# A float32 two-block model: order of copies and weight sums around the first fast tile

**Profile.** How to read it: one execution, slowest core, us unless ns; L and a number is a source line. 1 busy time by engine, 2 the same in 40 slices (tenths; PEclk the granted TensorE clock), 3 DMA queues, 4 the chain that set the end, 5 groups by cost and what they waited for, 6 DMA issues and landing times. The chain is left out here.

```text
span 1970.5 us, 38279 instructions
## 1 busy us (share of the span) xinstructions
PE 1915.8 (97%) x13945; PEld 1760.5 (89%) x13945; DVE 1453.4 (74%) x1940; ACT 1025.2 (52%) x1695; POOL 878.2 (45%) x521
## 2 busy tenths in 40 slices
PE   8999999999999999999999999999999999999998
PEld 8999999997779899989989998987775778999898
DVE  5977787785456987777798778777666548877876
ACT  5566654525224566664556666445245435666643
POOL 3454444634335455543635555244441044555433
PEclk9999999999999999999999999999999999999999
DMA  6233334322312233334323333343311022333332
GB/s 176 65 106 97 97 87 115 86 57 75 108 57 62 86 107 106 101 91 117 88 75 107 106 106 107 86 118 101 73 51 43 2 85 76 107 106 104 99 86 86
DMA packets 344605, 178.05 MB, mean 90 GB/s; under 512 B 18715, under 2 KB 340118, under 8 KB 344494
## 3 DMA queue, kind: packets, MB, share of 16 engines
q1 hardware_dynamic: 342640, 175.46, 31.4%
q10 hardware_dynamic: 1854, 1.07, 0.2%
HBM read 174.42 MB, written 2.10 MB: 90 GB/s over the span
## 5 line engine op out<-in xcount | busy, mean ns | idle before, releaser
L3399 PE MATMUL ps<-xop,whi 128*128 128x256 f32 (+1 forms) x4032 | 724.6, 282 | 14.1 <-ACT wa L845 7.8
L3399 PEld LDWEIGHTS ps<-xop,whi 128*128 128x128 f32 x4032 | 622.5, 189 | 16.8 <-POOL wlo L595 8.5
L3399 PE MATMUL ps<-xop,wlo 128*128 128x256 f32 (+1 forms) x2016 | 568.8, 282 | 0.0
L536 POOL TENSOR_TENSOR wlo<-raw,whi 128x1024 fp32r<-128x1024 f32 x94 | 234.0, 2498 | 382.4 <-ACT whi L697 372.3
L595 POOL TENSOR_TENSOR wlo<-raw,whi 128x512 fp32r<-128x512 f32 x212 | 292.4, 1383 | 219.4 <-ACT whi L827 219.4
L3399 PEld LDWEIGHTS ps<-xop,wlo 128*128 128x128 f32 x2016 | 380.2, 189 | 0.0
L827 ACT ACTIVATE whi<-stage 128x512 fp32r<-128x512 f32 x216 | 136.6, 632 | 208.6 <-DVE stage L1933 130.9
L3337 PE MATMUL ps<-xop,whi 128*128 128x256 f32 (+1 forms) x896 | 215.4, 284 | 12.3 <-DVE hT L2123 7.5
L3076 PE MATMUL ps<-xhi,whi 128*128 128x512 f32 (+2 forms) x624 | 211.7, 369 | 1.7 <-DVE xlo L1829 1.5
L3076 PE MATMUL ps<-xlo,whi 128*128 128x512 f32 (+2 forms) x624 | 205.2, 358 | 0.0
L3076 PE MATMUL ps<-xhi,wlo 128*128 128x512 f32 (+2 forms) x624 | 204.7, 357 | 0.0
(11 more groups left out here) (463 smaller groups left out, 4001.3 us busy)
## 6 DMA issues: line engine op xcount, KB each, us to landing
raw<-in_ffn_w_in SPq DMA_DIRECT2D x88, 512.0 KB, 3.8
raw<-in_ffn_w_gate SPq DMA_DIRECT2D x44, 512.0 KB, 3.8
raw<-in_ffn_w_up SPq DMA_DIRECT2D x44, 512.0 KB, 3.9
raw<-in_ffn_w_out SPq DMA_DIRECT2D x32, 512.0 KB, 4.4
raw<-in_ffn_w_down SPq DMA_DIRECT2D x32, 512.0 KB, 4.4
raw<-in_a_w_in SPq DMA_DIRECT2D x24, 512.0 KB, 4.0
raw<-in_w_in SPq DMA_DIRECT2D x19, 512.0 KB, 3.9
raw<-in_ffn_w_out SPq DMA_DIRECT2D x16, 384.0 KB, 3.5
```

The costliest lines, as they stand in the source:

```text
L536: pool.tensor_tensor(wlo[:, u % SLOTS, :], raw[:, u % SLOTS, :], whi[:, u % SLOTS, :].bitcast(F32), ALU.subtract).then_inc(lo_done, 1)
L3399: ins = pe.matmul(ps[:, bank_, 0:h], w[l][:, k * P:(k + 1) * P], x[r][:, k * h:(k + 1) * h], start=start and k == 0 and q == 0, stop=k == ...
```

**Old kernel.**

| what | before |
| --- | --- |
| time, median of 3 runs | 1976.89 us |
| the profiled execution's own time | 1972.32 us |
| its span | 1970.5 us |
| granted TensorE clock, mean | 0.993 |
| busy PE / DVE / ACT / GpSimd | 97% / 74% / 52% / 45% |
| matmuls of the fast tiles (L3399) | 6048, 724.6 + 568.8 us busy |
| idle of PE before them (high part) | 14.1 us |

**Computes.**

```
def swiglu(x, w_in, w_out):
    gu = x @ w_in
    return (silu(gu[..., :D_FF]) * gu[..., D_FF:]) @ w_out

h = h + 0.5 * rmsnorm(swiglu(rmsnorm(h, ..), ffn_w_in[0], ffn_w_out[0]), ..)   # 528 tokens
h = h + rmsnorm(mlstm_mixer(rmsnorm(h, ..), ..), ..)
h = h + 0.5 * rmsnorm(swiglu(rmsnorm(h, ..), ffn_w_in[1], ffn_w_out[1]), ..)   # 512 tokens from here
h = h[:, 16:]
h = h + 0.5 * ((silu(n1 @ w_gate) * (n1 @ w_up)) @ w_down)      # n1 = rms_norm(h)
h = h + concat(mla_group(..), retention_group(..)) @ w_o
h = h + 0.5 * ((silu(n2 @ w_gate) * (n2 @ w_up)) @ w_down)      # n2 = rms_norm(h)
return rms_norm(h, final_norm)
```

**Modification.** In the first fast tile of each layer ACT copies M5 and M6 right after the high part of S3, before it takes up the next tile's blocks; in later tiles nothing moves. DVE makes S3 of the first tile before the low parts of S2 and S4 instead of behind them, and the low part of the sixth token operand (that of S3) before `conv_up(3)` instead of behind it. No instruction is added or left out.

```
@@ act_ffn, body(st)
             hi_sum(st, "S3", "M7")
+            if first:
+                keep(st, "M5", m5_of(n), d, None)
+                keep(st, "M6", kept(n)[:, 1, :], a, None)
             if not last:
                 keep_a21(nxt)
                 hi_a11(nxt)
             else:
                 hid_hi(0, 4)
-            keep(st, "M5", m5_of(n), d, None if first else done(i, "c22", before(st)))
+            if not first:
+                keep(st, "M5", m5_of(n), d, done(i, "c22", before(st)))
             if not last:
                 hi_sum(nxt, "S1", "M5")
...
             hi(st, "A22", raw_blocks(i, c)["A22"], "M4")
-            keep(st, "M6", kept(n)[:, 1, :], a, None)
+            if not first:
+                keep(st, "M6", kept(n)[:, 1, :], a, None)
@@ dve_ffn
         s2(start)
         s4(start)
+        s3(start)
         lo(start, "S2")
         x_lo(4, 5)
         lo(start, "S4")
-        s3(start)
+        x_lo(5, 6)
         conv_up(3)
-        x_lo(5, 6)
         body(start)
```

**Estimate beforehand.** The prediction took VectorE's chain up to M4 of each first fast tile as the bound: collisions of 0.4, 1.1, 1.1 and 0.4 us sum to +3.0, less a little for TensorE's earlier start, giving 1979.5 us, range 1975.5 to 1983.0.

**After the run.** About level: a run takes 0.20% more time than it did.

The changed kernel takes 1978.8 us (median of 22 runs, 1969.95 to 1983.69) against 1972.27 us for the kernel before in 22 runs (1968.64 to 1980.18). The ratio on record, 1.0020 with an interval of 1.0010 to 1.0029, makes it slower by about 3.9 us; the two medians differ by 6.5 us and the two means by 4.3 (1974.03 and 1978.37), and the text goes by the ratio. The 1976.89 us shown ahead of the prediction was the median of three runs in the upper part of that spread. The profiled execution of the changed kernel took 1978.84 us.

A forecast was written before the change was run, and what follows sets the result against it.

The forecast's parts named there:

- The waits move and are not won: First fast tiles: closing 13.3 us of gaps brings TensorE up to 3 us earlier to M4, where it waits for VectorE.
- VectorE's chain gets longer by collisions with GpSimd: First fast tiles: colliding low parts add 0.4 us in layers one and four, 1.1 in two and three; +3.0 us.
- No change that counts: Whole kernel: 1979.5 us, within 0.2% of the time before, chance 0.60.
- VectorE's +3.0 us: First fast tiles, all four layers: the sum of the added VectorE collisions with GpSimd, 0.15%.
- the step of +2.6 us: Whole kernel, from 1976.89 to 1979.5 us: VectorE's +3.0 us less a little for TensorE's earlier start.
- most of the 13.3 us would be won: Rival, first fast tiles: VectorE falls one turn less behind, near 1966 us; faster by over 0.2% had chance 0.12.
- The slow side's account: Rival: every layer loses 1.1 us and M3 waits for S4's low part, +5 us, 1982; slower by over 0.2%: 0.28.

**Why the prediction was right in kind and short of one cause.**

**Main cause of the measured outcome.** The change took away TensorE's waits for ACT's copies in the first fast tile of each layer, but TensorE there runs level with VectorE, whose last step before M4 (`corner`) became later. (A fast tile is seven products, M1 to M7; M4 of the first tile runs behind M1 and M5 of the second and needs `corner`, an addition that VectorE makes after its work on the second tile's weights.) So the waits were moved to M4, gathered into one of 2.69 to 2.71 us in each of the four layers, and M4 started later than before: by the longer VectorE chain, 2.5 us in all, and behind the gathered wait TensorE more often ran at half clock, 1.7 us a time. The kernel got slower by 0.20% (interval 0.10% to 0.29%), about 3.9 us.

**The waits move and are not won: right.** The prediction said that up to 3 us a layer would come back in front of M4, because VectorE's `corner` and its next instruction, the low part of the weight sum S2, end only just in time. The changed kernel's trace has four waits for `corner`, 10.8 us, where 7.8 us of waits for copies stood. With ACT's part of the change alone the kernel took 1971.43 us, 0.9991 of the kernel before (0.9977 to 1.0005): nothing won, and 1.68 to 1.75 us of wait in front of each of the four M4. And with 1.2 us taken out of VectorE's chain (the low part of one token operand set to zero), M4's wait fell by those 1.2 us, from 2.69 to 1.47, and the kernel took 0.9970 of the time before. VectorE sets M4's start.

**VectorE's chain gets longer by collisions with GpSimd: right, a little too large.** The forecast was 0.4, 1.1, 1.1 and 0.4 us in the four layers, 3.0 in all; measured were 0.21, 0.94, 0.92 and 0.40, 2.5. The trace shows the two engines taking turns: the low part of the weight sum S4, which took VectorE 0.68 us before, took 1.78 beside one of GpSimd's, and a token low part takes 2.31 beside GpSimd, in both kernels, and 1.21 with GpSimd idle. The Trainium skill says of this, on the page SBUF — State Buffer, section "SBUF: two separate sides", that VectorE and GpSimd share a pair of ports under an exclusive lock, taken also by a VectorE instruction with two SBUF inputs, and that the one that comes second waits for the other's whole instruction. The trace agrees in size: 1.78 and 2.31 us are each 1.1 us over the time alone, and a low part of GpSimd's that goes first lasts 1.28 us.

**"No change that counts": the step that fell short.** The prediction called the result no change, with VectorE's +3.0 us as the whole price, and put nothing down for TensorE's clock. The measured 0.20% lies on the border of 0.2% that it drew, so the time alone does not decide between its "no change" and "slower"; the term for the clock is what was missing. In the trace of the changed kernel TensorE ran at 1.2 instead of 2.4 GHz for about 3.4 us behind M4's wait in three of four layers (three matmuls in 0.64 us instead of 0.36), and in a second trace of it, taken with a hold of GpSimd elsewhere, in three of four again. The two matching traces of the kernel before have such stretches in one layer and in two, one of these twice as long, so four in all. That is one stretch more per execution, 1.7 us; with the chain's 2.5 us it makes 4.2, against 3.9 measured. Counts from two traces each are few. Over the runs (56 before, 22 after) the mean granted clock is 0.9936 before and 0.9928 after the change, which is 1.6 us, and with the hold 0.9952 and 0.9934, which is 3.6 of 4.3 us: the clock has a share in both, but how the loss divides between clock and chain is known only to a microsecond or two. That the clock can be won back rests on a run: with 18 useless matmuls put ahead of M4's wait in each layer, which then was 0.54 to 0.98 us, VectorE's chain stayed as long as in the changed kernel, the clock stayed full in all four layers, and the kernel took 0.9993 of the time before (0.9979 to 1.0008) instead of 1.0020. That is about 5 us for three stretches of 1.7, and the mean clock of its runs, 0.9947, accounts for 3.7 of them; whether the event told below came less often in these runs was not counted. With VectorE's new order alone, TensorE waited 3.5 to 3.9 us in a single place in three layers, lost clock in those three and kept it in the fourth behind 2.06 us, and the kernel took 1.0027 of the time before.

The Trainium skill, on the page TensorE: Matmul & The Clock Gate, section "Part 1: The HAM clock gate", says that the clock has two levels and that a monitor of how busy TensorE has lately been chooses between them. The traces agree on both levels: 0.36 and 0.64 us for three matmuls, and the lower one behind waits. By that rule moving a wait need not be neutral, which the prediction took it to be; what the gathered wait cost here rests on the runs.

**The time itself: 1979.5 forecast, 1978.8 measured, and that close by luck.** It was built on 1976.89 us, the median of three runs; 22 runs of the kernel before gave 1972.27. The start was 4.6 us too high and the step of +2.6 us too small (3.9 by the ratio, 6.5 between the medians), and the two errors nearly cancel. Their spread, 1968.6 to 1980.2, comes mostly from an event behind the first layer: in three of the six traces without a hold VectorE's last addition of a sum falls beside GpSimd's low parts, takes 2.73 instead of 0.71 us, and TensorE stands for 4.93 us. With GpSimd held until that sum was done, the kernel before took 1970.09 us with a spread of 4.4 us, and the changed one 1974.39: the change costs 4.3 us without the event as well. The hold made the kernel before 3.0 us faster and the changed one 2.4, so on average the event costs both about the same and explains none of the difference beyond the noise.

**The rivals.** That most of the 13.3 us would be won did not come, because VectorE fell behind instead of catching up. The slow side's account, a full extra turn of GpSimd in every layer and a wait of M3 for the later low part of S4, came in two of four: 0.92 to 0.94 us of chain, and 0.55 and 0.63 us before M3.

**What to carry to other kernels.**

A wait taken from one instruction is won only if the engine behind the next wait has time to spare: before moving copies forward, follow the other engine's chain to the next place where they meet, here 0.1 us of slack. Where it has none, shorten that engine's chain, or leave the waits spread out: waits of under 2 us, one or two to a layer, were followed by four half-clock stretches in eight layers here, single ones of 2.7 us by six in eight. Reordering instructions of VectorE among GpSimd's changes which of them collide, so count the collisions in the new order as well.

**What the runs showed of the hardware.**

The changed kernel became about 5 us faster by executing 72 more matmuls that compute nothing. TensorE then kept its full clock behind the wait: the mean clock of its runs rose from 0.9928 to 0.9947, worth 3.7 us. In the traces of the changed kernel and of the five runs that vary it, a single wait of 2.69 us or more was followed by, or ended in, half clock in 9 of 11 layers, and one of 1.75 us or less in 1 of 12 (ACT's part alone, the filled wait, the shorter chain); the same wait of 2.7 us in the second layer of both traces of the changed kernel passed without it, so half clock behind such a wait is frequent here and not certain.
